# The relative bias in 16 indirect transfers between the gathers of layer 0

**Profile.** How to read it: one execution, slowest core, us unless ns; L and a number is a source line. 1 busy time by engine, 2 the same in 40 slices (tenths; PEclk the granted TensorE clock), 3 DMA queues, 4 the chain that set the end, 5 groups by cost and what they waited for, 6 DMA issues and landing times.

```text
span 711.9 us, 7133 instructions; the slowest of 8 cores (650.9 to 711.9 us)
## 1 busy us (share of the span) xinstructions
PE 586.2 (82%) x2112; PEld 283.2 (40%) x2112; DVE 526.7 (74%) x1237; ACT 205.1 (29%) x447; POOL 319.3 (45%) x272
## 2 busy tenths in 40 slices
PE   6999999995999999787786868778996776656777
PEld 3667776774556544232222323222653230101111
DVE  5577799978968788785968778666336879787565
ACT  4586787652131313020020202001233030202002
POOL 5423443324444455364554544445224456645340
PEclk9999999998899999999999999999998797867569
DMA  8999999999999999999999999999978999999995
GB/s 250 283 388 394 411 390 357 336 349 321 425 419 421 422 421 419 423 421 421 420 423 421 421 421 422 421 420 418 420 314 317 425 420 421 423 420 421 422 423 207
DMA packets 44037, 279.26 MB, mean 392 GB/s; under 512 B 5792, under 2 KB 6304, under 8 KB 12640
## 3 DMA queue, kind: packets, MB, share of 16 engines
q0 software_dynamic: 36800, 261.37, 90.1%
q1 hardware_dynamic: 7200, 17.45, 7.4%
HBM read 278.54 MB, written 0.26 MB: 392 GB/s over the span
## 4 chain that ended last, share of the span: by engine, by line
PE 33%; DMA 30%; DVE 22%; issue 8%; ACT 3%; POOL 2%; SPq 1%; POOLq 0%; DVEq 0%; ACTq 0%
DMA uv<-experts,expert 24%; PE ps L1457 9%; DVE gain L986 6%; DMA uv<-experts,expert_uv 4%; DVE w_lo L811 3%; PE ps L1243 3%; PE ps L1244 3%; PE ps L1245 3%; PE ps L1279 3%; PE ps L1352 2%; PE ps L1463 2%; DMA raw<-stream 2%; DVE diag L1007 2%; PE ps L1395 2%; POOL uv L517 1%
## 5 line engine op out<-in xcount | busy, mean ns | idle before, releaser
L517 POOL DMA_INDIRECT uv<-experts,expert x186 | 227.6, 1224 | 234.7 <-PE ps L1457 135.2
L1457 PE MATMUL ps<-uv,diag 128*128 128x512 f32 x512 | 247.8, 615 | 55.8 <-DVE diag L1007 54.7
L986 DVE CUSTOM_DVE_ANT_0 gain<-uv,h_sb 128x1024 f32<-128x1024 f32 x192 | 234.8, 1223 | 53.1 <-DMA uv<-experts,expert 51.5
L1457 PEld LDWEIGHTS ps<-uv,diag 128*128 128x128 f32 x512 | 90.4, 191 | 195.7 <-DVE diag L1007 127.1
L619 ACT ACTIVATE act_v<-dot 128x1 f32<-128x1 f32 x192 | 38.8, 202 | 357.9 <-DVE dot L986 357.7
L1463 PE MATMUL ps<-uv,diag 128*64 128x512 f32 x256 | 93.4, 824 | 47.2 <-DVE diag L1007 46.1
L495 POOL DMA_INDIRECT raw<-pairs,pair_row x57 | 70.2, 1231 | 118.7 <-DVE w_lo L811 48.0
L811 DVE TENSOR_TENSOR w_lo<-raw,w_hi 128x1024 fp32r<-128x1024 f32 x72 | 85.5, 1220 | 25.9 <-ACT w_hi L567 22.7
L567 ACT ACTIVATE w_hi<-raw 128x1024 fp32r<-128x1024 f32 x72 | 75.1, 1060 | 27.5 <-PE ps L1245 14.9
L1007 DVE TENSOR_SCALAR diag<-ident,act_v,gate 128x128 f32<-128x128 f32 x128 | 45.4, 354 | 35.2 <-ACT act_v L619 35.2
L1463 PEld LDWEIGHTS ps<-uv,diag 128*64 128x64 f32 x256 | 15.5, 165 | 119.1 <-DVE diag L1007 113.6
(11 more groups left out here) (242 smaller groups left out, 576.5 us busy)
## 6 DMA issues: line engine op xcount, KB each, us to landing
raw<-stream SPq DMA_DIRECT2D x10, 512.0 KB, 11.6
gb<-ln_gb SPq DMA_DIRECT2D x8, 384.0 KB
uv<-experts,expert POOLq DMA_INDIRECT x186
keys<-keys SPq DMA_DIRECT2D x2, 1024.0 KB, 8.6
bias_bc<-bias_rows SPq DMA_DIRECT2D x4, 256.0 KB, 21.1
raw<-pairs,pair_row POOLq DMA_INDIRECT x57, 10.9
ws_rows<-ws_rows SPq DMA_DIRECT2D x1, 768.0 KB, 29.7
x_sb<-x_win SPq DMA_DIRECT2D x1, 512.0 KB, 4.4
```

Of the source, the lines that this page charges most:

```text
L517: pool.indirect_dma_start(uv[:, n % UV, :], None, a[f"experts{layer}"], bass.IndirectOffsetOnAxis(expert[:, s:s + 1], 0), bounds_check=EXP ...
L986: nc.vector.tensor_tensor_reduce(gain[:], uv[:, r, 0:D], h[:], 1.0, 0.0, ALU.mult, ALU.add, dot[:, s:s + 1]).then_inc(dot_done, 1)
L1457: mm = nc.tensor.matmul(ps[:, ACC + half, :], diag[:, at_diag, :], uv[:, r, D + half * HALF:D + (half + 1) * HALF], start=s == 0, stop=last)
```

**Old kernel.**

| what | value |
|---|---|
| time, median of 3 runs | 712.74 us (712.18 to 713.52) |
| the profiled execution's span, slowest core (core 2) | 711.9 us |
| spans of cores 0, 4, 6 | 708.3, 708.3, 710.9 us |
| spans of the odd cores | 650.9 to 653.3 us |
| PE / DVE / ACT / POOL busy | 586.2 / 526.7 / 205.1 / 319.3 us |
| DMA | 279.26 MB, mean 392 GB/s |

**Task.**

```python
# per token: 8 heads x 16 experts, chosen by product keys
def block_fn(args):
    xb, eb, gb = args
    u_sel = jnp.take(u_table, eb, axis=0)
    v_sel = jnp.take(v_table, eb, axis=0)
    act = jax.nn.gelu(jnp.einsum('td,tkd->tk', xb, u_sel), approximate=False) * gb
    return jnp.einsum('tk,tkd->td', act, v_sel)
...
# layer 1, attention
logits = jnp.einsum('bcqhgd,bcshd->bchgqs', q, kb).astype(jnp.float32) + bias
logits = jnp.where(valid[None, :, None, None, None, :], logits, NEG_INF)
```

**Change tried.** The bias is no longer loaded by one transfer on SP. POOL issues it in 16 indirect transfers, one after each of the gathers 2, 9, 16, ... 107 of layer 0. Each has 128 row numbers, of which 8 are in range (two groups of four neighbouring partitions); the other 120 are out of bounds and are skipped. Before a part is issued POOL waits for the part before it. The row numbers come in a new small input, which POOL turns into integers once, ahead of the first gather. The mask is still loaded by SP, with a semaphore of its own. DVE's sum of mask and bias moves from slot 8 to slot 115, PE's four products of it from slot 56 to slot 117.

```diff
-BIAS_MASK_AT = 8
-BIAS_MM_AT = 56
+BIAS_MASK_AT = 115
+BIAS_MM_AT = 117
+BIAS_PARTS = 16
+BIAS_PART_AT = {2 + 7 * part: part for part in range(BIAS_PARTS)}
...
             sp.wait_ge(hi_done, LOADS_AFTER)
+            sp.dma_start(part_at[:], a["part_at"]).then_inc(part_at_in, DONE)
...
-            for to, name in ((att_bias, "rel_bias"), (mask, "mask")):
-                sp.dma_start(to[:], a[name]).then_inc(att_bias_in, DONE)
+            sp.dma_start(mask[:], a["mask"]).then_inc(mask_in, DONE)
...
+            def bias_part(part):
+
+                if part:
+                    pool.wait_ge(att_bias_in, DONE * part)
+                pool.indirect_dma_start(att_bias[:].rearrange("p j k -> p (j k)"), None, a["rel_bias"].rearrange(
+                    "p j k -> p (j k)"), bass.IndirectOffsetOnAxis(part_row[:, part:part + 1], 0), bounds_check=P - 1,
+                                        oob_is_err=False).then_inc(att_bias_in, DONE)
...
             pair(PAIRS_EARLY)
 
+            pool.wait_ge(part_at_in, DONE)
+            nc.gpsimd.tensor_copy(part_row[:], part_at[:]).then_inc(part_row_done, 1)
+            pool.wait_ge(part_row_done, 1)
             for s in range(SLOTS[0] - SPLIT):
                 gather(0, s)
+                if s in BIAS_PART_AT:
+                    bias_part(BIAS_PART_AT[s])
             gather_halves(0)
...
                     if layer == 0 and s == BIAS_MASK_AT:
-                        dve.wait_ge(att_bias_in, 2 * DONE)
+                        dve.wait_ge(mask_in, DONE)
+                        dve.wait_ge(att_bias_in, BIAS_PARTS * DONE)
                         nc.vector.tensor_tensor(att_bias[:], att_bias[:], mask[:].unsqueeze(1).broadcast_to(
                             [P, LOGITS, P]), ALU.add).then_inc(mask_added, 1)
...
+        "part_at": (np.arange(P)[:, None] + P * (8 * (np.arange(P)[:, None] // 64) + np.arange(P)[:, None] // 4 % 8
+                                                 != np.arange(BIAS_PARTS)[None, :])).astype(np.float32),
```

More of the change, by code:

```diff
@@ L252, in build @@
         pair_row = take("pair_row", [P, PAIRS_IN], U32)
+        part_at = take("part_at", [P, BIAS_PARTS])
+        part_row = take("part_row", [P, BIAS_PARTS], U32)
         h0 = region(11 * KB)
@@ L343, in build @@
         pair_row_done = sem("pair_row_done")
+        part_at_in = sem("part_at_in")
+        part_row_done = sem("part_row_done")
+        mask_in = sem("mask_in")
         pair_in = [sem(f"pair_in{s}") for s in range(RAW // 2)]
@@ L1884 @@
         if twin:
-            kept = ("role", "pair_at", "ident", "experts0", "experts1")
+            kept = ("role", "pair_at", "part_at", "ident", "experts0", "experts1")
             mine = {k: v if k in kept else np.zeros_like(v) for k, v in mine.items()}
```

**After the run.** The kernel now needs 0.79% more time.

The changed kernel takes 719.31 us (median of 20 runs), the kernel before 712.88 us (20 runs). From here on the few executions in which a whole die ran slow (735.13 us among the 20 of the changed kernel) are left out. The ratio is then 1.0079, with a 95% interval of 1.0064 to 1.0093: slower by 0.8%.

What follows compares the result with a forecast made beforehand. The prediction took the DMA engines to bound layer 0's gathers. Its sum was 712.7 + 1.25 (bytes) - 0.4 (returned in front) + 0.3 (parts) = about 713.9 us, range 712.2 to 717.5.

Steps and rivals of the forecast that it cites:

- The stage and its bound: From about 170 us to the end of layer 0's gathers: DMA engines bind, so added bytes come out at the end.
- The bytes, 1.25 us: Middle of layer 0's gathers: the moved bias load, 0.524 MB at 421 GB/s, adds 1.25 us.
- The give-back in front, 0.4 us: Before layer 0's gathers: two thirds of the old bias load had landed without competing, so only about 0.4 us returns.
- faster rival: Front of layer 0: bias load overlaps first gathers more, all 1.9 us return, 712.1 us; faster by over 0.2% had 0.10.
- The parts' overhead, 0.3 us by a guess: Among layer 0's gathers: the 16 parts' completion packets and short uneven engine loads add some 0.3 us in all.
- The fear of a large cost per skipped row: In the 16 parts: a cost for each skipped row would give 717 us or more; no separate chance given.
- The late mask sum and products, and POOL's work, off the path: Layer 0: mask sum (1.22 us), products (2.4 us) and POOL's 16 us for parts fit in slack, adding nothing.

**Why the prediction was wrong, and where it was right.**

The kernel became slower by 0.79% (719.31 us against 712.88 us); forecast were 713.9 us and at most 717.5. The main cause is that the DMA engines, saturated all through layer 0's gathers, got more to do in three ways: the bytes of the bias moved into that stretch (about 1.2 us of it), the small packets of the 16 parts (about 1.1 us), and gathers made slower by a shift of 128 B in the buffers' addresses (about 1.2 us). Together they account for the 3.4 us by which the stretch grew in the traces (326.2 to 329.6 us from the first gather to the last dot). The forecast had the first, put the second at 0.3 us, and left out the third.

**The stage and its bound: right.** The forecast took layer 0's gathers to be bound by the DMA engines, so that any bytes added there come out at the end. The stretch runs at a DMA share of 1.01. Loading the bias by one plain transfer in mid-layer made six slots last 15.9 instead of 14.7 us, and with gather packets of 309.3 instead of 314.2 ns the stretch fell from 326.2 to 321.7 us.

**The bytes, 1.25 us: right.** The kernel with the plain mid-layer load had 1.2 us more stretch than the same kernel with the load in front. At the old buffer addresses the same comparison gave 1.6 us of stretch and 1.3 us of time.

**The give-back in front, 0.4 us: wrong, nothing shows.** The forecast had a third of the old load's time come back where it had stood. With and without the bias load ahead of the first gather, and all else equal, the dot of slot 50 came 133.9 to 134.4 and 133.8 to 134.3 us after the first gather. The load used time in which the engines had room: on core 6 their share was 0.85 and 0.93 in the two 4 us windows around it, and in the changed kernel 0.76 and 0.63; on core 2 it was 0.81 and 0.85, and then 0.42 and 0.96. The first gather began at 164.1 to 166.6 us on the busy cores before and at 164.0 to 165.8 us after. (The forecast's faster rival, 712.1 us, rested on a larger give-back, and its sum left out the forecast's own 0.3 us for the parts.)

**The parts' overhead, 0.3 us by a guess: mis-sized, it is 0.7 to 1.1 us.** Parts that skip all their rows and move nothing lengthened the stretch by 1.1 us, about 8 ns of an engine for each of the 2,304 small packets; at the old buffer addresses the difference between 16 parts and one plain mid-layer load was 0.7 us. Parts that fetch 256 B of all 128 rows and skip none cost as much in all (1.0 us), though they are only 16 packets of 2 KB each and part of their cost is in longer packets of the gathers, so a price per packet alone doesn't explain both. The fear of a large cost per skipped row was unfounded, though each is counted as a 4 KB read (HBM reads 286.41 instead of 278.54 MB).

**Missing altogether: the shift of the gather buffers' addresses, 1.0 to 1.3 us of stretch.** The change takes two new tiles of 64 B a partition ahead of the ring of gather buffers, so that the ring begins 128 B further on. An unused tile of 128 B in the kernel before, and nothing else, raised the 8 KB packets from 314.2 to 314.9 ns, lengthened the stretch by 1.0 us and the kernel by 0.17% (0.01 to 0.34). The changed kernel with its two tiles taken last had 314.2 ns again, 1.3 us less stretch, and was 0.45% slower than before instead of 0.79%. The full diff has both new tiles; the forecast's sum has no term for them. Without this cost (the two tiles last) the changed kernel took 716.79 us, inside the forecast's range.

**The late mask sum and products, and POOL's work, off the path: right.** The late sum and products alone gave a ratio of 0.9992 (0.9983 to 1.0001). The wait of each part for the part before ended last only twice in the layer, for 3.3 us in all, and the DMA share stayed at 1.01 (core 6):

```profile
POOL uv L526 <- DMA att_bias<-rel_bias,part_row: 3.3, 2, 2.6
```

**What stays open.** The traces locate 3.4 us of the 6.4, and the profiled execution was the quickest of 20. The core spans of all recorded executions say more. Take of each the median of its four busy cores: the mean of these was 709.2 us before (60 executions, from the comparisons above) and 714.3 us after, 5.1 us more. By this measure the pad of 128 B alone costs 1.9 us, the bytes at the old buffer addresses 1.4 us and the empty parts 1.2 us, each with a standard error of about 0.2 us. That is 4.5 of the 5.1 us, and the shift is the largest of the three. The ratios agree but are looser: 0.17 or 0.34% for the shift, 0.21 or 0.24% for the bytes and 0.12 or 0.32% for the parts, by which kernels are compared, where 0.79% was measured.

About 1 us more comes from the slowest of the four busy cores, which stood on average 2.6 us above their median after and 1.6 us before. In 13 of 19 executions of the changed kernel a core spanned 716 us or more, in none of 60 before. No trace of the changed kernel holds such a core. The profile of the kernel with only the 128 B pad does: there core 0 spanned 716.2 us and the other three 709.6 to 712.4 us. The chains of its core 0 and then of core 2, in the same execution, end in:

```profile
689.70 19.59 DMA uv<-experts,expert_uv
709.29 0.04 issue
709.33 2.00 PE ps L1464 x4
```

```profile
689.96 15.08 DMA uv<-experts,expert_uv
705.04 0.04 issue
705.08 1.10 PE ps L1464 x4
```

The windows of core 0 at its end (PE, PEld, DVE, ACT, POOL busy, PEclk, DMA share, GB/s):

```profile
704.00:708.00 4.00, 1.05 (x4) 0.30 (x4) 1.55 (x3) 1.49 (x2) 0.00 (x0) 0.85 0.07 15
708.00:712.00 4.00, 2.90 (x8) 0.30 (x4) 0.00 (x0) 0.65 (x2) 0.00 (x0) 0.50 0.01 3
```

On core 0 the last gather took 19.6 us from its issue to its landing, on core 2 15.1 us. Meanwhile its DMA share was 0.07 of 16 engines, about one engine still at work. PE was busy for 1.05 of these 4 us, the granted clock fell to 0.50 (the lower level, 1.2 GHz), and the last products took 2.00 instead of 1.10 us. So one DMA engine behind the others at the end of layer 1 can make such a core. Whether it is this that holds up the changed kernel's cores, and why the change would make it more frequent, is not shown.

**What to carry to other kernels.**

Where the DMA engines are saturated, count packets as well as bytes: here each skipped index was a packet of its own, and each indirect transfer added 16 completions. A load in a stretch where the engines still have room is better left there. A diff that allocates anything also moves every buffer behind it; put new small tiles last, or compare against the old kernel with a pad of their size, before blaming the rest of the change. And try where the buffers of the largest transfers begin: 352 B of padding gained more (1.05%) than the whole change lost (0.79%).

**What the runs showed of the hardware that was not expected.**

Moving the ring of gather buffers within a partition changes the speed of every gather into it. Three offsets were seen, by the kernels' allocation: 160 B above a multiple of 512 B (before), 288 B above one (the changed kernel, or a pad of 128 B), and on a multiple (a pad of 352 B). The 8 KB packets took 314.2, 314.9 and 309.3 ns, the rate in a saturated window of layer 0 was 421, 420 and 427 GB/s, and the whole kernel took 712.6 us before, 705.1 us with the ring on the multiple. The other tiles behind the pad moved too. The packets that changed are the gathers' own, which speaks for the ring's offset, but no run moved the ring alone.

The Trainium skill (DMA: Bandwidth & Descriptors, How a descriptor splits into AXI transactions) says that when a descriptor doesn't start on a multiple of 256 B, its first transaction starts at the multiple below, and the bytes before the start are fetched unused and cost beats of 32 B. It says so of what a transaction reads; applied to the ring, which is written, an estimate is 5 extra beats on 256 for the ring before (160 B past a multiple of 256) and 1 for the changed kernel (32 B past), +2.0% and +0.4%. The traces agree that the aligned ring is the fastest (314.2 / 309.3 = +1.6%), and disagree on the order of the other two (314.9 / 309.3 = +1.8% for the one with 1 extra beat). Here the measurement decides: the rule doesn't carry over to this case as applied, and which property of the offset counts is left open by three points.

Rows skipped by an indirect transfer are counted as full reads of HBM (7.87 MB for 1,920 rows of 4 KB) and leave no such time: reads in that counter are no measure of load. In the packet records each skipped row is a packet of 4 B that lasts about 9 ns, while rows of 256 B, fetched in full, appear eight to a packet (16 packets of 2,048 B for 128 rows, 84 ns each).
